# Hybrid decoder step: a fourth mixed chunk in a raw weight slot, a later split of value weights, and the samples' weights ahead of a combination

### What does this kernel compute?

```python
def layer(x, pos, prev_pool, prev_conv, attend, lam_init, p):
    h = rms_norm(x, p['norm1_g'])
    proj = h @ p['w_in']                     # [pool 512 | q 512 | k 512 | v 512]
    q, k = rope(q, pos), rope(k, pos)        # 4 heads x 2 components x 64
    pool_y, new_pool = pool_mixer(u, prev_pool, pos, p['pool_w'], p['pool_scale'])
    o = attend(q, k, v, lam)                 # softmax 1 - lam * softmax 2, times v
    attn_y = (rms_norm(o, p['subln_g']) * (1.0 - lam_init)).reshape(B, T, ATTN_W)
    x = x + jnp.concatenate([pool_y, attn_y], axis=-1) @ p['w_out']
    f, new_conv = conv_ffn(rms_norm(x, p['norm2_g']), prev_conv, p['w_up'], p['conv_w'],
                           p['conv_b'], p['w_down'])
    return x + f, k, v, new_pool, new_conv
```

### What does the change do?

One more chunk, the last pooled head's (chunk 3), comes back into a raw weight slot; chunks 4 and 5 move up into `rot` and `k_buf[0]`, and no chunk uses `v_T` any more. Chunks 2, 3 and 4 are made high in head 2's last step, 2 and 3 low too; the order in which the first block of the output projection takes the chunks is changed to match, and VectorE's minima of the next scores come before chunk 0's low half. In heads 0 to 2 GpSimd splits the next head's value weights in step 3, behind the gathers of value pages 8 and 9, not in step 1 behind key pages 4 and 5. In the same heads VectorE makes the samples' weights in step 5 ahead of the combination for step 6.

```diff
-CHUNKS, RAW_CHUNKS, CHUNK_AT = 6, 3, 18
+CHUNKS, RAW_CHUNKS, CHUNK_AT = 6, 4, 18
...
-CHUNK_ORDER = (0, 1, 2, 3, 4, 6, 5)
-FIRST_OUT = [(0, 0), (0, 1), (0, 2), (1, 0), (1, 1), (1, 2), (0, 3), (0, 4), (1, 3), (0, 5), (0, 6), (1, 4), (1, 5),
+CHUNK_ORDER = (0, 1, 2, 3, 4, 5, 6)
+FIRST_OUT = [(0, 0), (0, 1), (0, 2), (0, 3), (0, 4), (1, 0), (1, 1), (1, 2), (1, 3), (0, 5), (1, 4), (1, 5), (0, 6),
              (1, 6)]
...
-            return (rot, k_buf[0], v_T, q_buf[0])[c - RAW_CHUNKS]
+            return (rot, k_buf[0], q_buf[0])[c - RAW_CHUNKS]
...  SyncE
-                    elif c == RAW_CHUNKS + 1:
+                    else:
                         full(sp, ("s", it - 1, QT_N - 1, 1))
                         freed(sp, ("kt", it - 1, 1))
-                    else:
-                        full(sp, ("vt", it, 1))
-                        full(sp, ("vs", it))
...
                     if h == N_HEADS - 2:
+                        load_chunk(l, 4)
+                        load_chunk(l, 5)
+                        load_q(h + 3)
                         load_chunk(l, 3)
-                        load_chunk(l, 4)
-                        load_q(h + 3)
                     spread_q(it + 1)
...
                 store_v(it + 1)
-                load_chunk(l, 5)
...  GpSimd
                             load(it, 4)
                             load(it, 5)
-                            if not final:
-                                split_lo(l, U_V(h + 1))
...
                             load(it, 8)
                             load(it, 9)
+                            if not final:
+                                split_lo(l, U_V(h + 1))
...  ScalarE
+                        if final and s == 0:
+                            chunk_high(l, 5)
                         take_p(it, s, 0)
...
-                        if final and s == 0:
-                            chunk_high(l, 3)
...
-                        if final and s == 0:
-                            chunk_high(l, 4)
...
                             if final:
                                 chunk_high(l, 6)
-                                chunk_high(l, 5)
...
                             if h == N_HEADS - 2 and s == 7:
+                                chunk_high(l, 3)
                                 take_v(it + 1, NT - 1)
+                                chunk_high(l, 4)
...  VectorE
+                        if follows:
+                            maxima(*after)
                         if h == N_HEADS - 2 and s == 7:
                             chunk_low(l, 0)
-                        if follows:
-                            maxima(*after)
                         if final and s == 0:
-                            chunk_low(l, 2)
+                            chunk_low(l, 4)
...
                         if follows:
+                            if s == 5 and not final:
+                                soft_weights(it)
                             combine(*after, not behind)
...
+                        if h == N_HEADS - 2 and s == 7:
+                            chunk_low(l, 2)
+                            chunk_low(l, 3)
...
-                        if s == 5:
+                        if s == 5 and final:
                             soft_weights(it)
...
-                            for c in (3, 4, 6, 5):
+                            for c in (5, 6):
                                 chunk_low(l, c)
```

### What did one profiled run look like?

One profiled execution on the slowest core, in us unless ns is written; L12 is line 12 of the kernel. 1 busy time (PEld: TensorE's weight loads), 2 busy tenths in 40 slices (PEclk: granted clock), 3 DMA queues, 4 the chain that ended last, 5 costly groups with the idle time before them and its releaser, 6 DMA issues.

```text
span 2453.3 us, 39409 instructions
## 1 busy us (share of the span) xinstructions
PE 2388.7 (97%) x16242; PEld 2303.0 (94%) x16242; DVE 1251.9 (51%) x1732; ACT 724.7 (30%) x1414; POOL 830.2 (34%) x554
## 2 busy tenths in 40 slices
PE   8999989999999999999999999899999999999998
PEld 7988879999999999999998888798999999999998
DVE  7766665563343343443475666546544333433445
ACT  5244442532121111212333444425221221212122
POOL 2177745322222222212233667631321222222221
PEclk9999999999999999999999999999999999999999
DMA  4365553211111111111223656430111111111112
GB/s 161 100 198 178 186 192 112 70 52 52 43 43 51 43 51 43 34 51 51 68 74 122 190 163 204 169 114 27 61 35 51 51 51 43 46 48 43 51 43 73
DMA packets 78059, 210.86 MB, mean 86 GB/s; under 512 B 8236, under 2 KB 29508, under 8 KB 77682
## 3 DMA queue, kind: packets, MB, share of 16 engines
q1 hardware_dynamic: 58000, 141.03, 17.8%
q0 software_dynamic: 18496, 67.58, 8.3%
q10 hardware_dynamic: 1458, 0.78, 0.1%
HBM read 181.35 MB, written 20.01 MB: 82 GB/s over the span
## 4 chain that ended last, share of the span: by engine, by line
PE 77%; DVE 7%; POOL 7%; issue 5%; ACT 2%; DMA 1%; ACTq 0%; SPq 0%; POOLq 0%; DVEq 0%
PE bank L995 37%; PE bank L1021 18%; PE bank L576 6%; PE bank L624 5%; POOL arena L1452 3%; PE bank L1071 2%; POOL arena L1444 2%; POOL w_lo L1406 1%; PE bank L711 1%; PE bank L767 1%; DVE act_lo L2128 1%; PE bank L790 1%; DVE parts_b L2340 1%; PE bank L686 1%; DVE arena L2138 1%
## 5 line engine op out<-in xcount | busy, mean ns | idle before, releaser
L1535 POOL TENSOR_TENSOR w_lo<-w_raw,w_hi 128x1024 fp32r<-128x1024 f32 x120 | 311.4, 2602 | 1039.3 <-ACT w_hi L1927 1039.3
L995 PE MATMUL bank<-act_hi,w_hi 128*128 128x344 f32 x1968 | 418.7, 321 | 1.6 <-POOL w_lo L1535 1.6
L995 PE MATMUL bank<-act_hi,w_lo 128*128 128x344 f32 x1968 | 417.5, 320 | 0.0
L995 PE MATMUL bank<-act_lo,w_hi 128*128 128x344 f32 x1968 | 415.5, 319 | 0.0
L1927 ACT ACTIVATE w_hi<-w_raw 128x1024 fp32r<-128x1024 f32 x126 | 131.4, 1060 | 853.5 <-PE bank L995 616.9
L995 PEld LDWEIGHTS bank<-act_hi,w_hi 128*128 128x128 f32 x1968 | 331.1, 188 | 3.0 <-POOL w_lo L1535 2.2
L995 PEld LDWEIGHTS bank<-act_hi,w_lo 128*128 128x128 f32 x1968 | 333.0, 189 | 0.0
L995 PEld LDWEIGHTS bank<-act_lo,w_hi 128*128 128x128 f32 x1968 | 327.9, 188 | 0.0
L2561 DVE TENSOR_TENSOR resid<-bank,resid 128x1032 f32<-128x1032 f32 x160 | 197.1, 1232 | 200.8 <-PE bank L1021 200.8
L1406 POOL TENSOR_TENSOR w_lo<-w_raw,w_hi 128x1024 fp32r<-128x1024 f32 (+1 forms) x62 | 150.0, 2420 | 200.7 <-ACT w_hi L1582 171.3
L576 PE MATMUL bank<-act_hi,w_hi 128*128 128x344 f32 x640 | 213.3, 333 | 1.9 <-ACT arena L1641 1.8
(11 more groups left out here) (281 smaller groups left out, 4542.8 us busy)
## 6 DMA issues: line engine op xcount, KB each, us to landing
w_raw<-in_w_up SPq DMA_DIRECT2D x88, 512.0 KB, 3.5
w_raw<-in_w_down SPq DMA_DIRECT2D x44, 512.0 KB, 3.5
w_raw<-in_w_in SPq DMA_DIRECT2D x32, 512.0 KB, 4.4
out<-arena SPq DMA_DIRECT2D x22, 512.0 KB, 3.6
arena<-arena SPq DMA_DIRECT2D x64, 129.0 KB, 2.4
w_raw<-in_w_out SPq DMA_DIRECT2D x16, 448.0 KB, 4.1
mix_spill<-arena SPq DMA_DIRECT2D x12, 516.0 KB, 3.5
arena<-in_x_prompt SPq DMA_DIRECT2D x8, 512.0 KB, 10.2
```

The source lines that it names most:

```text
L995: ins = pe.matmul(grp(u[0])[:, t, :], w_of(w, l, n, k), x[:, k, cols(t)], start=(k == 0 and n_ == 0), stop=(k == KC - 1 and n_ == 2))
L1535: pool.tensor_tensor(w_lo[:, slot, :], w_raw[:, r % SLOTS, 0:1024], w_hi[:, slot, :].bitcast(F32), ALU.subtract).then_inc(w_lo_done, 1)
```

### What were the times without the change?

| What | Value |
|---|---|
| median of 3 runs | 2449.57 us (2448.94 to 2451.72) |
| the profiled execution: own time, span | 2455.09 us, 2453.3 us |
| TensorE busy, weight load busy | 2388.7 us (97%), 2303.0 us (94%) |
| VectorE, ScalarE, GpSimd busy | 1251.9, 724.7, 830.2 us |
| TensorE busy share in 300 to 400 us, 1480 to 1580 us | 89.72%, 90.92% |
| its granted clock in 330 to 340, 340 to 350, 350 to 360, 360 to 370 us | 0.92, 0.91, 0.83, 1.00 of full speed |

### What did the forecast say?

TensorE, busy for 97% of the span, was taken to bound the kernel; 6.7 + 2 + 4 + 4 - 4, about 12 to 13 us, should bring 2449.6 to about 2437 us, between 2430 and 2445.

### What happened to the run time?

New time over old: 1.0158, so slower.

The kernel got slower: 2487.52 us (median of 4 runs) against 2450.64, a ratio of 1.0158 with a 95% interval of 1.0142 to 1.0173. That is 37 us slower, where 2437 us, 12 to 13 us faster, had been forecast.

A forecast was written before the change was run, and what follows sets the result against it.

The forecast's parts named there:

- the term of 4 us: Next head's rotated keys, behind the later split in SyncE's queue: VectorE waits a little in six heads, TensorE loses about 4 us.
- 2 us for the clock: Just behind the output projection's waits for chunks: the clock of 0.83 should recover, for about 2 us.
- 6.7 for the chunks: Output projection's first block: of 7.7 us waiting for VectorE's low halves of mixed chunks, all but about 1 us goes.
- 4 for the new place of the minima: Before head 3, minima ahead of chunk 0's low half: the 2.6 us wait shrinks about 2 us per layer, 4 in all.
- 4 for the samples' weights: Samples' weights made ahead of a combination: 4 of the 6.4 us TensorE waits for them to free a bank are won.
- The named way to the other side: Rotated keys 5 us or more late in all six heads: up to 30 us lost against about 17 won, 2462 us; slower 0.03.

### Why was the prediction wrong?

The prediction said 2437 us, a gain of 12 to 13. The kernel took 2487.5 against 2450.6.

**The main cause.** GpSimd's split of the next head's value weights was moved behind two value gathers. The raw slot is free only after the split, so SyncE's next load into it waits; and SyncE works its queue in order, with the rotated copy of the next head's keys behind that load. The keys came 6 to 8 us too late in each of six heads: VectorE waited 41.4 us for them, and TensorE 41.9 us for the sums and the normalisation that VectorE does behind the rotation. With the split alone put back the kernel took 2432.5 us, so its place cost 55 us; with the split alone moved in the kernel before, 2495.2 against 2450.1. With the split left late and only the keys' copies put ahead of the blocked load in SyncE's queue it took 2431.8 us. So it was neither the split's work nor its lateness but what stood behind its reload in the queue.

**The step that failed.** The prediction saw this chain and priced it at 4 us. It reckoned that 3 to 5 us would be left for two transfers, that VectorE would wait "a little", and that TensorE would lose about 4 us in all. The time left was right: in all six heads VectorE was ready 3.6 to 3.7 us after the first of the keys' copies was issued (in head 2 of the first layer issued at 319.70, ready at 323.31). The time of the transfers was mis-sized, and no row had been given for it. The queue had five to issue, a load of 516 KB and four copies of 129 KB, and from the first copy's issue to VectorE's start 10.0 to 11.2 us passed (11.2 in head 2). So the term of 4 us measured 55. The kernel before showed that the copies would not be quick in that place. Over all such copies in that kernel the median to landing was 2.4 us, but in the stretch of 290 to 300 us of the kernel before, with two key gathers under way, it was 7.4:

```profile
arena<-arena SPq DMA_DIRECT2D x4, 129.0 KB, 7.4
arena<-in_cache_k,idx POOLq DMA_INDIRECT x2, 7.1
```

From the first issue (290.71) to the last landing (300.13) these four took 9.4 us, and 8.9 to 10.3 us in the six heads. There it did no harm, since nobody needed the keys for another 8 to 11 us. In the changed kernel the four copies ran beside a load of 516 KB and four value gathers, and took 10.5 us on average from the first issue to the last landing, against 9.7 before. What changed most is thus not their time but their start: VectorE needed the keys 18 to 21 us behind the first issue in the kernel before, and 3.6 us behind it in the changed one. Traffic is a smaller part: with two of the value gathers issued about 5 us later, VectorE's start came 8.5 us behind the first issue on average, not 10.5, and its wait fell from 41.4 to 29.1 us. The Trainium skill says in "DMA: Bandwidth & Descriptors", section "Issuing engines are not separate DMA queues", that transfers started by sync and by gpsimd end up on the same 16 DMA engines and interleave; this run, in which later gathers of GpSimd made SyncE's copies quicker by about 2 us, agrees.

**What multiplied it.** The 4 us counted no clock. In the 10 us that hold most of the 7.65 us gap in head 2 the granted clock was 0.56, and behind the gap the same matmul took 0.49 instead of 0.32 us. TensorE is busy 15.4 us longer in the changed kernel than in the one with the split put back, for the same instructions, and idle 40.6 us longer; together these are the 56.0 us between the two spans (55 us between the medians).

**What was right.** The rest of the change gives in sum what was forecast of it: 2 us for the clock, 6.7 for the chunks, 4 for the new place of the minima and 4 for the samples' weights, or 16.7 us, were counted, and with the split put back 17.5 us were measured. That the sum is so close is in part luck, since two errors offset each other. The chunks' waits went altogether (7.7 us), the wait for a bank at the samples' value products fell by 3.5 us of the 4 (from 8.4 to 4.9, as forecast of the minima's new place, which was not tested by itself), and about 2.7 us came back as a wait for VectorE's additions in the next block. The chunks' part with the minima, alone on the kernel before, measured 9.4 us (2450.07 to 2440.66), less than the 12.7 counted. The samples' weights gave 8 us more (2440.66 to 2432.54) where 4 of 6.4 were counted. The clock's 2 us cannot be sized: TensorE's busy time fell from 2388.7 to 2383.7 us with the chunks alone, but the profiled execution of the kernel before took 2455.1 us, some 4 us more than its median.

**The named way to the other side** was this one: keys 5 us or more late in six heads, 30 us lost against 17 won. It was 7 us, 42 us with the clock on top; and beside the late split the rest won only about 8 us (with the split alone moved the kernel took 2495.2 us). Of that shortfall of about 10 us 6.4 us are the wait for the samples' weights, which is absent as soon as the split is late, so that the change had nothing left to win there; that TensorE was simply held up earlier in the step is likely and not tested. What failed is thus a transfer time and the chance given to it, not a cause that was overlooked.

### What carries over to other kernels?

An instruction that frees a buffer sets the start of everything that stands behind the reload of that buffer in an in-order queue, not of the reload alone; before moving it, list what follows in the queue and what each transfer's reader can spare. Size such a transfer by its time to landing in that stretch, beside the traffic that will be there, from the first issue to the last landing, and not by its median over the kernel. Add the clock to such a wait: here six gaps of about 7 us were paid once as idle time (40.6 us) and again as slower matmuls (15.4 us).

### What did the runs show of the hardware?

VectorE's multiplication of two SBUF operands was held until GpSimd's subtraction on SBUF ended. Three starts of the keys' rotation in the run in which two value gathers were issued later, VectorE's timeline and then GpSimd's:

```profile
169.33 2.62 DVE L2187 TENSOR_TENSOR arena<-arena,con 128x1032 f32<-128x1032 f32 x1 [5.16 <-DMA arena<-arena]
...
246.66 3.30 DVE L2187 TENSOR_TENSOR arena<-arena,con 128x1032 f32<-128x1032 f32 x1 [4.48 <-DMA arena<-arena]
...
325.14 2.29 DVE L2187 TENSOR_TENSOR arena<-arena,con 128x1032 f32<-128x1032 f32 x1 [5.21 <-DMA arena<-arena]
```

```profile
168.47 2.38 POOL L1403 TENSOR_TENSOR w_lo<-w_raw,w_hi 128x1024 fp32r<-128x1024 f32 x1
...
246.49 2.37 POOL L1403 TENSOR_TENSOR w_lo<-w_raw,w_hi 128x1024 fp32r<-128x1024 f32 x1
...
324.22 2.11 POOL L1403 TENSOR_TENSOR w_lo<-w_raw,w_hi 128x896 fp32r<-128x896 f32 x1
```

GpSimd ends at 170.85, 248.86 and 326.33 us; VectorE ends at 171.95, 249.96 and 327.43, each time 1.10 us later, about the 1.23 us that the instruction takes by itself. The Trainium skill states in "SBUF — State Buffer", section "Who interferes with whom", that a VectorE instruction with two SBUF inputs contends with a GpSimd instruction that reads SBUF, that the shared ports are an exclusive lock, and that the order of issue decides who blocks; these three rows agree, with GpSimd the first to start in each. In the last of the six heads VectorE's recorded start is the earlier one (1542.43 against 1542.78), and it was VectorE all the same that took 3.55 us and ended 1.10 us behind GpSimd, so that row does not fit the order.

The six rotations took 17.1 us instead of 7.4. That is why a wait for the keys that was made 12.3 us shorter in sum gave TensorE only 2.7 us at the samples' sums (41.9 to 39.2). The same shows in the kernel before: there chunk 0's low half started at 330.39 us and took 2.87 us, where others of its kind took 1.22, beside a subtraction of GpSimd that started at 330.07 and took 2.09.
